# Activation projections with the weights standing in float32 in two column tiles, and one gate moved among keys and values

### Which function is being tuned?

```python
h = rms_norm(x, norm_mix_g)                      # x: 512 x 1024
q_a,k_a,v_a, q_m,k_m,v_m,o_m, i_m,f_m, g_a,g_m = split(h @ w_in)   # 512-wide each; g_a, g_m 1024-wide
A = block_sparse_attention(rope(q_a), rope(k_a), v_a) @ w_branch_attn
M = (rms_norm(mlstm(conv(q_m), conv(k_m), v_m)) * sigmoid(o_m)) @ w_branch_mlstm
x = x + (sigmoid(g_a) * A + sigmoid(g_m) * M) @ w_out
u = causal_conv3(rms_norm(x, norm_ffn_g) @ w_up)                   # w_up: 1024 x 5632
x = x + (silu(u[:, :2816]) * u[:, 2816:]) @ w_down
out = rms_norm(x, norm_final_g)
```

### What does the change do?

The split into `w_hi` and `w_lo` is left for the eight loads of keys and values alone. `project` is replaced by `stand`: the raw float32 weights stand in the array, 64 columns at a time, in the two column tiles by turns, and the 66 (or 69) float32 activation columns stream past; the results come out with channels on partitions. The transposes `qmT`, `qT`, `mrgT`, `x2T` and `uT` are gone, and with them the token-major copies. The RMS sum of the second norm is a matmul (`ss2`), the residual enters the bank of the down projection by eight matmuls with the identity. The four tiles of `GM` lie among the steps of keys and values, `QM` moves from step 9 to 11. More SBUF regions are lent as slots, each between two places of `ORDER`; of the four own `w_hi` places three are left.

```diff
-N_HI = 4
+N_HI = 3
-UP_BANKS = 6, 7, 0, 1
+UP_BANKS = 2, 3, 4, 5, 0, 1
+W_TILE = 64
...
-    at = {3: [("gates_if",)], 8: [("rstd",)], 9: [("gates",), ("QM",)], 15: [("O",), ("gcol",), ("decay",), ("expm",)],
-          17: [("qmT",)], 18: [("cos",), ("sin",)], 27: [("QA",), ("num", 0)], 28: [("num", 1)],
-          29: [("qT",)]}
+    at = {3: [("gates_if",)], 8: [("rstd",)], 9: [("gates",)], 11: [("QM",)], 13: [("GM", 0, 0), ("GM", 0, 1)],
+          15: [("O",), ("gcol",), ("decay",), ("expm",)], 18: [("cos",), ("sin",)], 20: [("GM", 1, 0), ("GM", 1, 1)],
+          27: [("QA",), ("num", 0)], 28: [("num", 1)]}
...
-BESIDE = [("GM", 0, 0), ("GM", 0, 1), ("GM", 1, 0), ("GM", 1, 1), ("GA", 0, 0), ("GA", 0, 1), ("GA", 1, 0)]
+BESIDE = [("GA", 0, 0), ("GA", 0, 1), ("GA", 1, 0)]
...
-          ("GA", 1, 1), ("BA", 0), ("BM", 1), ("mrgT", 0), ("BA", 1), ("OUT", 0, 0), ("mrgT", 1), ("OUT", 1, 0),
-          ("OUT", 0, 1), ("x2T", 0), ("OUT", 1, 1), ("x2T", 1), ("UP", 0, 0), ("UP", 1, 0), ("UP", 0, 1), ("UP", 1, 1)]
+          ("GA", 1, 1), ("BA", 0), ("BM", 1), ("BA", 1), ("OUT", 0, 0), ("OUT", 1, 0), ("OUT", 0, 1), ("OUT", 1, 1),
+          ("UP", 0, 0), ("UP", 1, 0), ("ss2",), ("UP", 0, 1), ("UP", 1, 1)]
 for _u in range(2, NU):
-    ORDER += [("UP", _u, 0), ("UP", _u, 1), ("uT", _u - 2)]
-ORDER += [("DN", 0), ("uT", NU - 2), ("DN", 1), ("uT", NU - 1)] + [("DN", _c) for _c in range(2, NU)]
+    ORDER += [("UP", _u, 0), ("UP", _u, 1), ("DN", _u - 2)]
+ORDER += [("DN", NU - 2), ("DN", NU - 1)]
...
-            def project(tag, load, rows_, hi, lo, first, last, lo_wait=None, middle=None):
-                wh, wl = weights(load)
-                dst = B(tag)[0:rows_, :]
-                for k in range(KC):
-                    pe.matmul(dst, hi(k), wh[:, k, :], start=first and k == 0, stop=False)
-                    pe.matmul(dst, hi(k), wl[:, k, :], start=False, stop=False)
-                for k in range(KC):
-                    ins = pe.matmul(dst, lo(k), wh[:, k, :], start=False, stop=last and k == KC - 1)
+            def stand(tag, load, width, xs, first, last):
+                n = LOAD_AT[load]
+                if first:
+                    wait_bank(pe, tag)
+                pe.wait_ge(w_loaded[slot_of[n]], loads_into(n))
+                wv = blocks(raw(n))
+                dst = T(tag, 4, width)
+                for t in range(4):
+                    for k in range(KC):
+                        for at in range(0, P, W_TILE):
+                            c = t * P + at
+                            ins = pe.matmul(dst[at:at + W_TILE, t, :], wv[:, k, c:c + W_TILE], xs(k),
+                                            start=first and t == 0 and k == 0, stop=last and t == 3 and k == KC - 1)
                 ins.then_inc(fullsem(tag) if last else half_used, 1)
...
+                        for b in range(KT):
+                            n = b // 4
+                            pe.matmul(B(("DN",))[OWN * n:OWN * n + OWN, b % 4 * P:(b % 4 + 1) * P], x2T[:, b, HALO:],
+                                      ident[:, :], start=b % 4 == 0, stop=False)
...
+        for s in range(H_SLOTS):
+            by = (FIRST_HALF, VALUES)[s % 2]
+            lend(at_h + s * SLOT, by, tile_done(by))
+        for s in range(len(SPLITS) - N_HI, len(SPLITS)):
+            lend(hi_at[hi_of[s]], SPLITS[s], tile_done(SPLITS[s]))
+        lend(at_x, INPUT_DONE, ORDER.index(("gates_if",)))
+        lend(at_x + SLOT, INPUT_DONE, ORDER.index(("gates_if",)), ORDER.index(("kv", KA_DONE - 1)))
+        lend(at_p, ANGLES_DONE, ORDER.index(("kv", 10)), ORDER.index(("score", 0)))
+        lend(at_a + SLOT, ROWS_DONE, ORDER.index(("gcol",)), ORDER.index(("kv", SUBS - 4)))
+        for at in (at_x + SLOT, at_a, at_a + SLOT, at_p):
+            lend(at, HEADS_DONE, heads)
+        for at in (at_o, at_s):
+            lend(at, MLSTM_DONE, ORDER.index(("hmT",)))
```

More of the change, by code:

```diff
@@ L142 @@
 USED = [LOAD_AT[load] for item in ORDER for load in loads_of(item)]
-SPLIT = LOAD_AT[("DN", 0, 0)]
+SPLITS = [n for n, load in enumerate(LOADS) if load[0] in KV]
 def ends_bank(load):
@@ L156, in glu_late @@
 def glu_late(item):
-    if item[0] == "uT":
+    if item[0] == "UP" and item[2]:
         return item[1]
-    if item == ("DN", 2):
+    if item == ("DN", NU - 3):
         return NU
@@ L166 @@
 FIRST_HALF, VALUES = LOAD_AT[(KV[-1], 0, 0)], LOAD_AT[(KV[-1], 0, 1)]
[L171 to L195, removed]
+UPPER_AT = {4 * s - 6: s for s in range(N_HI, len(SPLITS))}
+LOWER_AT = {4 * s - 5: s for s in range(N_HI, len(SPLITS))}
+MLSTM_DONE, ANGLES_DONE, INPUT_DONE, HEADS_DONE, ROWS_DONE = -1, -2, -3, -4, -5
 def plan_banks():
@@ L228, in plan_banks @@
                 use(("attn",), 7)
+        elif halves and item[2]:
+            under_way.pop(item[:2], None)
         elif name == "UP":
[L230 to L235, removed]
+            use(item[:2], UP_BANKS[item[1] % len(UP_BANKS)])
+        elif name == "ss2":
+            use(item, 7)
         elif name == "DN":
@@ L244, in plan_banks @@
             use(item[:2], next_bank(8 if attended else 7))
-            if name in ("GA", "GM", "OUT"):
+            if halves:
                 under_way[item[:2]] = at[item[:2]][0]
         else:
-            use(item, 4 + turn % 3)
+            while 4 + turn % 3 in under_way.values():
+                turn += 1
+            use(item[:2], 4 + turn % 3)
+            if halves:
+                under_way[item[:2]] = 4 + turn % 3
             turn += 1
@@ L294, in build @@
         hT_lo = place("hT_lo", [P, KT, WIN], F32R, at_h + 2 * SLOT)
-        hi_at = [region(SLOT) for _ in range(N_HI)] + [at_x + i * SLOT for i in range(X_SLOTS)]
+        hi_at = [region(SLOT) for _ in range(N_HI)]
         hi_slots = [place(f"w_hi{i}", [P, CHUNK], F32R, a) for i, a in enumerate(hi_at)]
@@ L354, in build @@
         sinT = place("sinT", [P, NP_, 4, HALF], F32, at_s + NP_ * P * 4)
[L355 to L360, removed]
+        at_k = region(WIN * 4 + 2 * TR)
         mask_f = place("mask_f", [NQ, WIN], F32, at_k)
[L362 to L366, removed]
+        qmT, qcv = (place(n, [P, MH, NQ], F32, at_k + WIN * 4 + i * TR) for i, n in enumerate(("qmT", "qcv")))
+        assert at_s + SLOT <= base[0]
+        h_own, x_ownT = small("h_own", [P, KT, NQM]), small("x_ownT", [P, KT, NQ])
+        gaT, gmT = small("gaT", [P, KT, NQ]), small("gmT", [P, KT, NQ])
+        hmT, aT, gF = small("hmT", [P, MH, NQ]), small("aT", [P, 4, NQ]), small("gF", [P, BW])
         mask_b = small("mask_b", [NQ, WIN], BF16)
@@ L389, in build, with deal @@
-        slot_at += [at_o, at_s + 2 * TR, at_p]
+        slot_at = [region(SLOT) for _ in range(n_base)]
+        slots, lo_slots = [], []
+        def deal(count, at_first, more):
+            place_of = {load: k for k, item in enumerate(ORDER) for load in loads_of(item)}
+            free = [(-1, s, None, len(ORDER)) for s in range(at_first)] + more
+            slot_of, freed_by = [], []
+            for n in range(count):
+                used_at = place_of[LOADS[n]]
+                _, s, by, until = pick = min(f for f in free if used_at < f[3])
+                assert pick[0] < used_at, (n, pick)
+                free.remove(pick)
+                slot_of.append(s)
+                freed_by.append(by)
+                free.append((used_at, s, n, until))
+            return slot_of, freed_by
@@ new lines, in build, with tile_done, lend @@
+        hi_of = [s % N_HI for s in range(len(SPLITS))]
+        def tile_done(n):
+            return next(k for k, item in enumerate(ORDER) if LOADS[n] in loads_of(item))
+        more = []
+        def lend(at, by, begin, end=len(ORDER)):
+            if at not in slot_at:
+                slot_at.append(at)
+            more.append((begin, slot_at.index(at), by, end))
+        heads = ORDER.index(("atT",))
+        for s in range(H_SLOTS):
+            by = (FIRST_HALF, VALUES)[s % 2]
+            lend(at_h + s * SLOT, by, tile_done(by))
@@ L390, in build @@
+        for at in (at_o, at_s):
+            lend(at, MLSTM_DONE, ORDER.index(("hmT",)))
+        slot_of, freed_by = deal(len(LOADS), n_base, more)
         slots = [place(f"w_slot{i}", [P, CHUNK], F32, a) for i, a in enumerate(slot_at)]
         lo_slots = [place(f"w_lo{i}", [P, CHUNK], F32R, a) for i, a in enumerate(slot_at)]
[L394 to L405, removed]
@@ L408, in build @@
[L408 to L416, removed]
@@ L427, in build @@
         x_loaded = [sem(f"x_loaded{c}") for c in range(KC + 1)]
-        xt_loaded, xown_loaded, gf_loaded, x2_moved = [sem(f"xt_loaded{t}") for t in range(NT)], sem("xown_loaded"), sem("gf_loaded"), sem("x2_moved")
+        xt_loaded, gf_loaded = [sem(f"xt_loaded{t}") for t in range(NT)], sem("gf_loaded")
         par_loaded, wif_loaded, mask_loaded, valid_loaded = (
@@ L514, in raw, with hi @@
             return slots[slot_of[n]][:, :]
-        def hi(n):
-            return hi_slots[hi_of[n]][:, :]
+        def hi(s):
```

(129 more changed lines are left out.)

331 lines of the change are left out of this document (110 added, 221 removed).

### What did one profiled run look like?

How to read it: one execution, slowest core, us unless ns; L and a number is a source line. 1 busy time by engine, 2 the same in 40 slices (tenths; PEclk the granted TensorE clock), 3 DMA queues, 4 the chain that set the end, 5 groups by cost and what they waited for, 6 DMA issues and landing times.

```text
span 289.0 us, 4501 instructions; the slowest of 8 cores (285.2 to 289.0 us)
## 1 busy us (share of the span) xinstructions
PE 270.1 (93%) x1327; PEld 180.3 (62%) x1327; DVE 200.3 (69%) x355; ACT 180.9 (63%) x261; POOL 86.7 (30%) x46
## 2 busy tenths in 40 slices
PE   4698989999899989999999999999999999999990
PEld 4484865787578868778655685656566665663320
DVE  0567785988867477555659899866699996675503
ACT  2547689546243586726589878438999699735401
POOL 1000008059006000784230002864400438950000
PEclk9699999999869999999999999999999999999997
DMA  6999991277820421199499999999999999999931
GB/s 89 278 310 361 308 341 35 122 277 214 296 87 0 145 86 62 29 310 312 168 315 291 336 333 337 297 378 335 330 331 330 386 330 323 339 337 344 341 126 36
DMA packets 11830, 72.29 MB, mean 250 GB/s; under 512 B 1365, under 2 KB 1621, under 8 KB 3743
## 3 DMA queue, kind: packets, MB, share of 16 engines
q1 hardware_dynamic: 11583, 71.73, 75.5%
q10 hardware_dynamic: 224, 0.28, 0.3%
HBM read 71.48 MB, written 0.26 MB: 248 GB/s over the span
## 4 chain that ended last, share of the span: by engine, by line
PE 60%; DVE 15%; DMA 11%; issue 6%; SPq 3%; ACT 3%; DVEq 1%; ACTq 0%
PE ps L1321 12%; PE ps L1316 12%; PE ps L1317 12%; DMA w_slot<-w 11%; PE ps L1291 5%; PE ps L1292 5%; PE ps L1293 5%; DVE w_lo L525 2%; PE ps L1328 2%; DVE cacc L1049 2%; SPq L546 2%; ACT ps L708 1%; PE ps L1502 1%; PE ps L1488 1%; PE ps L1443 1%
## 5 line engine op out<-in xcount | busy, mean ns | idle before, releaser
L610 POOL TENSOR_TENSOR w_lo<-w_slot,w_hi 128x1024 fp32r<-128x1024 f32 x30 | 83.1, 2801 | 128.8 <-ACT w_hi L627 128.8
L627 ACT ACTIVATE w_hi<-w_slot 128x2048 fp32r<-128x2048 f32 x51 | 96.3, 1917 | 26.8 <-DMA w_slot<-w 15.0
L525 DVE TENSOR_TENSOR w_lo<-w_slot,w_hi 128x2048 fp32r<-128x2048 f32 x36 | 83.1, 2331 | 4.7 <-ACT w_hi L627 2.5
L1316 PE MATMUL ps<-w_hi,h_hi 128*66 128x512 f32 x136 | 53.9, 397 | 0.1
L1317 PE MATMUL ps<-w_lo,h_hi 128*66 128x512 f32 x136 | 53.6, 394 | 0.0
L1321 PE MATMUL ps<-w_hi,h_lo 128*66 128x512 f32 x136 | 37.0, 394 | 0.0
L1291 PE MATMUL ps<-hT_hi,w_hi 128*128 128x512 f32 x64 | 26.7, 417 | 1.2 <-DVE w_lo L525 1.2
L1316 PEld LDWEIGHTS ps<-w_hi,h_hi 128*66 128x66 f32 x136 | 18.6, 136 | 12.7 <-issue 1.4
L1292 PE MATMUL ps<-hT_lo,w_hi 128*128 128x512 f32 x64 | 26.4, 412 | 0.0
L1321 PEld LDWEIGHTS ps<-w_hi,h_lo 128*66 128x66 f32 x136 | 18.4, 137 | 12.6
L1293 PE MATMUL ps<-hT_hi,w_lo 128*128 128x512 f32 x64 | 26.2, 410 | 0.0
(11 more groups left out here) (258 smaller groups left out, 376.7 us busy)
## 6 DMA issues: line engine op xcount, KB each, us to landing
w_slot<-w SPq DMA_DIRECT2D x62, 1024.0 KB, 14.6
xt<-x_tok SPq DMA_DIRECT2D x4, 512.0 KB, 16.5
x_win<-xT SPq DMA_DIRECT2D x4, 256.0 KB, 7.3
w_slot<-w SPq DMA_DIRECT2D x4, 256.0 KB, 8.1
x_win<-xT SPq DMA_DIRECT2D x1, 1024.0 KB, 10.4
x_own<-x_own SPq DMA_DIRECT2D x1, 264.0 KB
x<-x_own SPq DMA_DIRECT2D x1, 264.0 KB
gF<-g_final SPq DMA_DIRECT2D x2, 128.0 KB, 11.4
```

The costliest lines, as they stand in the source:

```text
L525: eng.tensor_tensor(lo(n), raw(n), hi(n).bitcast(F32), ALU.subtract).then_inc(done, 1)
L610: ins = pool.tensor_tensor(lo(n)[:, cols], raw(n)[:, cols], hi(n)[:, cols].bitcast(F32), ALU.subtract)
L627: act.activation(hi(n), raw(n), ACT.Copy).then_inc(hi_ready, 1)
L1316: pe.matmul(dst, hi(k), wh[:, k, :], start=first and k == 0, stop=False)
```

### How long did it take before?

| what | value |
|---|---|
| time, median of three runs | 293.25 us (289.82 to 302.63) |
| the profiled execution: its time, and its span | 290.51 us, 289.0 us |
| spans of the eight cores | 285.2 to 289.0 us |
| busy: PE, PEld | 270.1 us (93%), 180.3 us (62%) |
| busy: DVE, ACT, POOL | 200.3, 180.9, 86.7 us |
| moved by DMA | 72.29 MB, mean 250 GB/s |
| PE on the chain that ended last | 60% (DMA 11%, DVE 15%) |
| 95 to 122 us: PE busy, DMA share | 26.14 of 27 us, 0.24 |
| 190 to 255 us: PE busy, DMA share | 64.68 of 65 us, 1.00 |
| 255 to 285 us: PE busy, DMA share | 26.95 of 30 us, 0.72 |

### What happened to the run time?

New time over old: 1.0435, so slower.

The changed kernel took 304.75 us (median of four runs, 302.96 to 306.69), the kernel before 292.3 us: a ratio of 1.0435, 95% interval 1.032 to 1.055. It is slower by 4%. The ratio leaves out the executions of 306.69 us and, before, 302.63 us, as the chip at times runs a whole execution slower at a lower granted clock, mostly on one die; where a chip ran the kernel before only so, the spans of cores 0 to 3, which were not disturbed there, are compared. The profiled execution took 305.15 us, its span is 303.6 us.

A forecast was written before the change was run, and what follows sets the result against it. TensorE was taken to bound nearly everywhere, DMA close behind; TensorE's 20 and 7 us savings end it near 262 us, but DMA, 19 us earlier, sets a span near 270 us, plus 2 to 4 us: 274 us, range 260 to 302.

The forecast's parts named there:

- A load of a projection costs 2.3 us of TensorE in place of 2.74 us: Projections on TensorE: 32 x 71 ns a load if short matmuls pair; over 44 loads this takes off 20 us.
- The rival that they would not pair: Projections: short matmuls at 71 ns each, 4.5 us a load, time about 360 us; no own chance, slower overall 0.18.
- TensorE alone would end near 262 us: Whole kernel: cheaper loads take off 20 us, dropped transposes about 7 us; TensorE alone ends near 262 us of span.
- DMA ends later than TensorE and sets the end: Late stretch already full; five to seven loads fetched earlier, 6 x 3.1 = 19 us, give a span near 270 us.
- The gate among keys and values costs nothing on balance: Keys and values: the gate's four moved tiles, with lent slots, counted only as letting five to seven loads be fetched earlier.
- At 50 ns a record it would be a few microseconds above the time before.: Projections: half-way case between paired and unpaired short matmuls, a few microseconds above the time before; no own chance given.

### Why the forecast of a faster kernel was wrong

The forecast was 274 us, and the kernel took 304.75 us, 4% more than the kernel before. The main cause of the measured outcome is the supply of TensorE's instructions. The change makes a load of a projection out of 32 float32 matmuls, 128 instructions, where it had 24. While DMA is filled by the weights, these arrive more slowly than TensorE works through them: in the 82 us from 182 to 264 us it was busy for only 61.0 us. Its stops on "issue", 23.8 us in twelve pieces over the whole kernel, come every 250 or so instructions, 6.6 to 8.0 us apart while DMA was full, and each ended 0.8 to 1.6 us after a packet of 16.5 KB had landed on the instruction queue. In the kernel before such packets began 16 to 30 us apart, and it has no such stop. With a quarter of the instructions and the same TensorE time per load (half of the contraction left out) it was busy for 81.3 of those 82 us, with DMA as full; but its granted clock was lower there, 0.67, and the kernel still took 1.017 of the kernel before. With one empty instruction more per matmul the stops moved from every 126th to every 101st record, 252 and 253 instructions. The stops also ended when DMA went idle. The Trainium skill, Runtime: NRT & Kernel Launch, section Instruction fetch mechanics, says that a sequencer refills its instruction memory in blocks of 16 KiB, 256 instructions, over a DMA queue of its own, and that crossing a block costs little that isn't hidden. The trace agrees with the block (29 packets with 0.48 MB) and not with the cost, which was 1 to 3.4 us a block here.

Point by point:

- *A load of a projection costs 2.3 us of TensorE in place of 2.74 us, since short matmuls in two column tiles run in pairs.* Right, and better than said: 2.0 us. The rival that they would not pair (4.5 us a load) did not come. The Trainium skill, TensorE: Matmul & The Clock Gate, section Measured speedup vs the span model, gives 2.38 times the speed for three column tiles of 32 with 512 moving columns, which no run here shows. What the trace shows is two tiles of 64 with 66 moving columns, at 31 ns a record, where a lone tile of 66 standing and 64 moving columns took 71 ns.
- *TensorE alone would end near 262 us.* This is the step that failed. It took the busy time per load as TensorE's pace and put the supply of its instructions at nothing, though a load needs 128 of them in place of 24. From the end of keys and values on, 38 loads of 2.74 us became 34 of 2.0 us, which is 36 us less, and the transposes take 6 us less, yet this part takes 149.3 us after 148.8 us. TensorE was idle there for 36.9 us in place of 7.9 us: 23.8 us are the stops, and 5 us are other waits. Its busy time fell by 28.5 us (140.9 to 112.4) and not by 42. A lower clock took a good part of the rest, how much isn't split off: from 182 to 264 us its granted mean was 0.90, where it had been 1.00 in this stage, 126 records took 5.53 us once (granted clock 0.71) where they took 3.96 us elsewhere, and the down projection was busy for 23.3 us in place of 19.8 us. That the stops brought the clock down isn't shown: with a quarter of the instructions there were none, and it was lower still. New work is small: the sum of squares as a matmul took 3.7 us, at a granted clock of 0.50, and putting in the residual 1.5 us.
- *DMA ends later than TensorE and sets the end.* Wrong, in the end and in its size. Five to seven loads more were to be fetched before keys and values were done, which was to save 19 us. By 140.2 us, where keys and values had ended in the kernel before, DMA had moved 28.5 MB against 27.1 MB, one load more; it was six more (33.2 MB) only when they ended, 14 us later. The last weights had landed by about 271 us in place of 277 us, 6 us earlier, and the kernel ended 33 us after them, where it had been 12 us.
- *The gate among keys and values costs nothing on balance.* It was counted only as DMA gained. Keys and values ended at 154.3 us in place of 140.2 us. Of these 14 us the gate's four loads are 7.9 us, a wait of TensorE for ScalarE's `osigT` was 7.1 us (1.0 us before), one for VectorE's `gate_parts` 3.4 us (none listed before; at most 2.4 us on the other cores), and six cheaper loads take off 4.4 us. What the first of the two waits comes from wasn't tried; the timeline shows ScalarE's `osigT` right behind three waits for VectorE's `cacc`. The gate isn't its reason: with the gate put back beside attention the wait was 8.2 to 10.0 us, and keys and values ended 4.6 us earlier (medians of the eight cores), 9 us later than before the change. That kernel took 313.9 to 318.5 us, its cores 0 to 3 1.09 of the kernel before, where the changed kernel has 1.04: its stops sum to 28.4 to 33.6 us a core in place of 20.2 to 24.2 us. On balance the gate's move was a gain, and some 7 us of it are stops that it saves.
- *"At 50 ns a record it would be a few microseconds above the time before."* The mean over the whole stretch was indeed 82 us / 1408 = 58 ns, but from stops between bursts of 31 ns, not from slow records. The words "a few" were too small by the prediction's own terms: 44 x (3.2 - 2.74) us less 7 us for the transposes is 13 us above. The range ended at 302 us, 3 us short.

Halving the bytes of the late projections (the other half of their weights left out) brought the kernel to 0.987 of the kernel before, from 1.0435, and the stops to 9.9 to 17.6 us a core. So competition with the weights on DMA is part of the cause, and since stops of up to 4.2 us remained with DMA 0.83 busy, how a block's time depends on the traffic isn't settled. When TensorE's queue asks for its next block isn't shown either.

### What carries over to other kernels?

Count an engine's instructions per microsecond beside its busy time when a change replaces few long instructions by many short ones. Here a block of 256 instructions took 6.6 to 8.0 us to follow the last one while DMA was full, and TensorE, which went through it in 4 to 5.5 us, stood still for the difference. Stops marked "issue" at a constant number of records, not at the bounds of a tile, are the mark of it in a trace, and a packet of the instruction queue that lands just before each of them ends. Prefetching data gave nothing back here, and half the bytes shortened the stops without ending them. A quarter of the instructions ended them, but the granted clock then fell to 0.67 in that stretch and took back most of the gain, so look at the clock too.

### What was not expected of the hardware?

- A pair of 128x64 float32 weight tiles with 66 moving columns runs at 31 ns a record, 64 records in 2.0 us; one with 128 standing columns takes 3.79 us / 32 = 118 ns. Two column tiles are thus almost twice as fast as one full tile in TensorE time, at double the instructions.
- An empty instruction on TensorE's queue is not free: matmuls of 512 columns started 0.30 us apart with four between them, against 0.23 us with none, and nine per matmul took the kernel from 335.75 to 536.74 us, 76 ns for each one added. In the kernel with nine the granted clock was 0.50 to 0.60 from 200 us on.
- The granted clock fell to 0.50 with TensorE busy without a pause (200 to 230 us of the kernel with 128 standing and 66 moving columns: 30.0 of 30 us busy, clock 0.50, that is 1.2 GHz). It was back at 1.00, 2.4 GHz, from 240 us on, when the down projection's matmuls of 512 columns lay among the others.
